# Attention of a two-layer mixer kernel: another order of VectorE's step, and keys before queries

## The chip, the cores and the metric

One Trainium2 chip, one of its cores. The metric is the device time of one execution in microseconds; three runs of the kernel before gave 2216.18, 2216.41 and 2216.81 us.

## The reference, cut to what matters

Two layers over 1152 tokens (1024 latent tokens, 128 prompt tokens), each with three branches; the change lies in the third, attention with 8 heads over low-rank keys and values:

```
q = (_rmsnorm(q_lat, w['q_norm_g']) @ w['w_q_up']).reshape(B, L, N_HEADS, QK_NOPE + QK_ROPE)
...
kv = (ckv_all @ w['w_kv_up']).reshape(B, Lk, N_HEADS, QK_NOPE + V_DIM)
k_nope, v = kv[..., :QK_NOPE], kv[..., QK_NOPE:]
...
s = jnp.einsum('bqhd,bkhd->bhqk', qblk, k, preferred_element_type=jnp.float32) * scale
p = jax.nn.softmax(s, axis=-1).astype(v.dtype)
return jnp.einsum('bhqk,bkhd->bqhd', p, v)
```

All is computed in float32 accuracy. TensorE gets each operand as a high part (rounded) and a low part (the rest), and a product of two such operands is three passes (`three_pass`, L1625 to L1627).

## The kernel before, in words

A layer runs through stages: norm, input projections, pooling and Fourier branches, attention, then gates, branch products and the output projection. Five engines work from five instruction streams that are written out by hand; semaphores are the only link between them, and each engine takes its own stream in order. TensorE's results go to eight PSUM banks by a fixed plan (`bank_plan`): in attention, banks 0 to 4 hold scores in turn, bank 5 holds the mixing of values (`mixed`), and banks 6 and 7 hold, alternately, the items of `attention_items`: turned probabilities and the products that make the next head's queries and keys. TensorE waits for a bank until the engines that read its last contents have counted it free (`pe_takes`).

Attention is 72 tiles per layer: 8 heads times 9 tiles of 128 queries. Tiles 0 to 7 of a head have 1152 keys in three parts of 384; tile 8 (the prompt) has one part of 128. A loop over steps s = 9h + j runs on all engines, each with its own order:

- TensorE (`PE_STEP`): three times in a step it turns a part of the probabilities of tile s - 1 (three transposes, L1817; with the last part one more, L1821, which turns the inverse sums), makes a part of the scores of tile s + 1 (L1625 to L1627), and a piece of the mixing of two tiles' turned probabilities with the values (L1842, L1843; `mix_slots`: pieces start in the second third of steps 3, 5 and 7 and of steps 0 and 2 of the next head). In the step for a prompt tile (j = 0) there is one turn only.
- At the end of TensorE's steps 1 to 6 of a head stands one item beside (`beside`): a product for the next head. Before, steps 1 to 3 make the query columns (two three-passes of 384 columns each) and steps 4 to 6 the keys (one three-pass each, of 512, 256 and 512 columns).
- ScalarE: ahead of each step the lift of a finished mixing (L869), then high parts of turned probabilities (L850, with the inverse sums, L857) and exponentials (L834) in turn; the high part of a query (L877) after the first third of the next step, the copy of a key product (L887) at the end of its own step.
- VectorE (`DVE_STEP`): the last maximum of tile s and its negative maximum (L1467, L1473), then the list quoted below: "beside" is the query value (PSUM times the rotation and scale, L1443), which frees its attention bank; "unmix" adds the two halves of a finished mixing (L1501) and frees bank 5; "low" is the low part of a turned group (L1480), which needs ScalarE's high part and frees its bank; "sum" makes the inverse sums. After step 7 of a head it makes the weights of the head after the next one (L1339 to L1357, for heads 2 to 7).
- GpSimd: low parts of queries (L1083), both parts of keys (L1094, L1096), the products of the mixing with its gate (L1109, L1112).

```
PE_STEP = (("turn", 0), ("score", 0), ("mix", 0), ("turn", 1), ("score", 1), ("mix", 1),
           ("turn", 2), ("score", 2), ("mix", 2))
DVE_STEP = (("beside", 0), ("unmix", 0), ("low", 0), ("sum", 0), ("max", 0), ("low", 1),
            ("max", 1), ("low", 2))
BESIDE_STEPS = (1, 2, 3, 4, 5, 6)
```

The first score of a head (tile 0, part 0, made in step 8 of the head before) waits for the low part of query columns 0 and for all three key splits (`scores`, waits on `q_low` and `k_low`). A key's copy and a query's value use the same buffer in SBUF (`ktmp` lies on `qtmp`), so the one waits until the other has been split; which waits for which follows from the order of queries and keys. SyncE's loads of the first gate weights go to space that the query's and key's low inputs held, and wait for the last item beside.

Of the kernel before, what the change touches and what calls it, by code (L numbers as in the profile page):

```python
# [35 lines left out]
HEADS = 8  # L36
# [150 lines left out]
def score_item(m, c):  # L187
# [7 lines left out]
STEPS = TILES + 3  # L195
PE_STEP = (("turn", 0), ("score", 0), ("mix", 0), ("turn", 1), ("score", 1), ("mix", 1),
           ("turn", 2), ("score", 2), ("mix", 2))
DVE_STEP = (("beside", 0), ("unmix", 0), ("low", 0), ("sum", 0), ("max", 0), ("low", 1),
            ("max", 1), ("low", 2))
GATE_STEPS = (TILES - TT + 2, TILES - TT + 4)  # L200
BESIDE_STEPS = (1, 2, 3, 4, 5, 6)
# [45 lines left out]
def beside(s):  # L247

    h, j = divmod(s, TT)
    if j in BESIDE_STEPS and h + 1 < HEADS:  # L250
        n = BESIDE_STEPS.index(j)
        return [("qk"[n // 3], h + 1, n % 3)]
    return []


def attention_items():

    order = [(kind, 0, i) for kind in "kq" for i in range(3)]
    for s in range(STEPS):
        if 1 <= s <= TILES:  # L260
            order += [("t", s - 1, g) for g in range(parts(s - 1))]
        order += beside(s)
    return {key: n for n, key in enumerate(order)}


def hybrid_step(nc, x_prompt, x_sample, cache_ckv, cache_krope, c, c_ctx, norm_g, w_mod, b_mod, w_in,
# [137 lines left out]
    def S(name):  # L404
        if name not in sems:
            sems[name] = nc.alloc_semaphore(name)
        return sems[name]
# [5 lines left out]
    attn = attention_items()  # L413

    def item(l, phase, n):
        first, banks, start = plan[(l, phase)]
        return first + n % banks, start[n % banks] + n // banks
# [8 lines left out]
    def filled(eng, l, phase, n):  # L426

        b, use = item(l, phase, n)
        eng.wait_ge(bank_full[b], use + 1)
        return b  # L430

    def read_out(eng, l, phase, n):

        b, use = item(l, phase, n)
        eng.wait_ge(bank_free[b], use + 1)
# [45 lines left out]
    for n, (srcs, _, _) in enumerate(units):  # L481
        arrivals[n % 4] += 16 * len(srcs)
        arrived_at.append(arrivals[n % 4])
# [5 lines left out]
    def raw_unit(n):  # L489

        if n in in_place:
            return ws_raw[:, in_place[n], 1]
        return raw[:, n % 4, :, 0:units[n][0][0][2].shape[-1]]
    split_no = {u: k for k, (u, _, _) in enumerate(split_plan)}
    split_k = {key: split_no[n] for key, n in unit_at.items() if n in split_no}

# [19 lines left out]
    def load_units(sp, lo, hi):  # L516
        for n in range(lo, hi):
            srcs = units[n][0]
            if n >= 4:
                _, k, release = units[n - 4]  # L520
                if k is not None:
                    sp.wait_ge(S("split_low"), k + 1)
                elif len(release) == 1:
                    sp.wait_ge(S("mod_sum"), release[0])
                else:
                    filled(sp, *release)
            for k0, k1, src in srcs:
                sp.dma_start(raw_unit(n)[:, k0:k1, :], src).then_inc(raw_in[n % 4], 16)
# [38 lines left out]
    def _(sp):  # L567
# [26 lines left out]
        for l in range(DEPTH):  # L594
# [32 lines left out]
            filled(sp, l, "feat", 29)  # L627
            sp.dma_start(seq_dft[:], tab["seq_dft"]).then_inc(S("dft_in"), 16)
            sp.dma_start(chan_dft[:], tab["chan_dft"]).then_inc(S("dft_in"), 16)
            filled(sp, l, "attn", attn[("k", HEADS - 1, 2)])  # L630
            load_units(sp, unit_at[("gate", l, 0)], unit_at[("gate", l, 1)] + 1)
            for u in range(2):
                load_branch(sp, l, u)
# [51 lines left out]
    def _(act):  # L685
# [58 lines left out]
        for l in range(DEPTH):  # L744
# [126 lines left out]
            def beside_high(kind, h, i):  # L871
                if kind == "q":
                    sl = slice(i * CH, (i + 1) * CH)
                    read_out(act, l, "attn", attn[(kind, h, i)])
                    if h >= 2 and i == 0:
                        filled(act, l, "score", (h - 1) * (3 * TT - 2) - 1)
                    a.activation(qT[:, h % 2, 0, sl], qtmp[:, i % 2, :], ACT.Copy).then_inc(S("q_high"), 1)  # L877
                elif kind == "k":
                    b = filled(act, l, "attn", attn[(kind, h, i)])
                    c0, c1 = K_CHUNKS[i]  # L880
                    o = K_PLACES[i]
                    act.wait_ge(S("q_low"), (l * HEADS + h) * 3 + (3 if h else 0))
                    if i == 2:
                        act.wait_ge(S("k_low"), (l * HEADS + h) * 3 + 1)
                    elif l * HEADS + h:
                        act.wait_ge(S("k_low"), (l * HEADS + h) * 3)
                    a.activation(ktmp[0:NOPE, o:o + c1 - c0], PS[0:NOPE, b, 0:c1 - c0], ACT.Copy).then_inc(bank_free[b], 1)  # L887
# [11 lines left out]
            for i in range(3):  # L899
                beside_high("k", 0, i)  # L900
            values_high(0, 0)
            values_high(0, 1)
            for i in range(3):
                beside_high("q", 0, i)
            for s in range(STEPS):
                if s and mixed_in(s - 1):
                    lift(*mixed_in(s - 1))
                for c in range(3):
                    if turned(s - 1, c) is not None:
                        turned_high(s - 1, turned(s - 1, c))  # L910
                    if s < TILES and c < parts(s):
                        exps(s, c)
                    if c == 0 and s:
                        for it in beside(s - 1):
                            if it[0] == "q":
                                beside_high(*it)
                for it in beside(s):
                    if it[0] == "k":
                        beside_high(*it)
                if new_values(s):  # L920
                    values_high(*new_values(s))
                if s in GATE_STEPS:
                    split_high(("gate", l, GATE_STEPS.index(s)))
# [270 lines left out]
    def _(dve):  # L1194
# [87 lines left out]
        for l in range(DEPTH):  # L1282
# [151 lines left out]
            def query_values(h, i):  # L1434

                b = filled(dve, l, "attn", attn[("q", h, i)])
                n = (l * HEADS + h) * 3 + i
                if n > 1:
                    dve.wait_ge(S("q_low"), n - 1 if i else n)
                if i == 0:  # L1440
                    dve.wait_ge(S("k_low"), (l * HEADS + h) * 3 + (0 if h else 3))
                sl = slice(i * CH, (i + 1) * CH)
                v.tensor_tensor(qtmp[:, i % 2, :], PS[:, b, 0:CH], q_scale[:, sl], ALU.mult).then_inc(bank_free[b], 1)  # L1443

# [16 lines left out]
            for i in range(3):  # L1461
                query_values(0, i)
# [6 lines left out]
            def negmaxes(m):  # L1469
                dve.wait_ge(S("partmax"), l * HEADS * (3 * TT - 2) + score_item(m, parts(m) - 1) + 1)  # L1470
                if m >= 2:
                    read_out(dve, l, "score", score_item(m - 2, parts(m - 2) - 1))
                v.tensor_reduce(negmax[:, m % 2:m % 2 + 1], partmax[:, m % 2, 0:parts(m)], AX.X, ALU.max, negate=True)\  # L1473
                    .then_inc(S("negmax"), 1)
# [31 lines left out]
            for s in range(STEPS):  # L1506
                if s < TILES:
                    maxes(s, parts(s) - 1)
                    negmaxes(s)
                for what, c in DVE_STEP:  # L1510
                    if what == "sum" and 1 <= s <= TILES:
                        sum_inverses(s - 1)
                    if what == "unmix" and s and mixed_in(s - 1):
                        unmix(*mixed_in(s - 1))
                    if what == "beside" and s:
                        for kind, hh, i in beside(s - 1):
                            if kind == "q":
                                query_values(hh, i)
                    if what == "max" and s + 1 < TILES and c < parts(s + 1) - 1:
                        maxes(s + 1, c)  # L1520
                    if what == "low" and turned(s - 1, c) is not None:
                        turned_low(s - 1, turned(s - 1, c))
                h, j = divmod(s, TT)
                if j == 7 and h + 2 < HEADS:
                    head_weights(h + 2)
                    head_weights_low(h + 2)
# [56 lines left out]
            for ch, pieces in ((0, (0, 1, 2)), (1, (3, 4, 5)), (2, (6,))):  # L1583
                gated_product(3 * KF - 1, ch)
                n = 9 * KF - 3 + ch
# [9 lines left out]
            for p in range(3):  # L1595
                o0, o1 = OUT_COLS[p]
                for t in range(TT):
                    n = p * TT + t
# [374 lines left out]
```

## Time and profile before

| what | us |
|---|---|
| median of three runs | 2216.41 |
| the profiled execution's own time | 2216.42 |
| its span, first to last instruction | 2214.3 |
| TensorE matmul busy | 2133.8 |
| VectorE busy | 1074.1 |
| ScalarE busy | 887.3 |
| GpSimd busy | 732.0 |

The attention of layer 0 lies at about 302 to 617 us of the span, that of layer 1 at about 1380 to 1700. A row of the timeline gives start, duration, engine, line, operation, output and inputs, and in brackets the idle time of the engine ahead of it and what ended it; "issue" stands where the profile shows nothing that the engine waited for. PE is TensorE, DVE VectorE, ACT ScalarE, POOL GpSimd, SP SyncE.

### The profile page before, as it was taken

Reading aid. Unit: us, or ns where it says so; the run is one execution under the profiler, and the core shown is the slowest. Engines: PE = TensorE matmul, PEld = TensorE weight load, DVE = VectorE, ACT = ScalarE, POOL = GpSimd, SP = SyncE. Lnnn points to the kernel's source line nnn. Section 1 sums busy time; section 2 is a strip of 40 time slices with the busy share of each in tenths; the row PEclk is TensorE's granted clock in tenths of the full one; section 3 lists DMA queues with packets and bytes.
Section 4 is the critical chain, followed back from the end, with each engine's and each line's share of the span. In section 5 each row is a group of like instructions: output and inputs, shape, how many; then the busy total and the mean of one; then the engine's idle time right before and its main releaser. Section 6 shows DMA issues by size and latency. Waiting matters only on the chain.

```text
span 2214.3 us, 36107 instructions
## 1 busy us (share of the span) xinstructions
PE 2133.8 (96%) x13185; PEld 2033.8 (92%) x13185; DVE 1074.1 (49%) x2775; ACT 887.3 (40%) x2223; POOL 732.0 (33%) x656
## 2 busy tenths in 40 slices
PE   6999999999999999999999999999999999999997
PEld 4899888888899999999989998888888999999997
DVE  2441268888764668663162314888886111120213
ACT  2421267787831212113152214787787122111312
POOL 1323133443422234333441312343443123433242
PEclk9999999999999999999999999999999999999999
DMA  9811000000353333324255100000014111111232
GB/s 280 266 30 31 26 1 1 2 1 2 121 156 86 93 84 101 81 64 144 73 194 163 40 1 25 2 1 1 2 35 171 48 37 48 43 46 39 63 124 86
DMA packets 194622, 155.68 MB, mean 70 GB/s; under 512 B 8636, under 2 KB 186000, under 8 KB 193424
## 3 DMA queue, kind: packets, MB, share of 16 engines
q1 hardware_dynamic: 194448, 153.38, 22.6%
q8 instruction: 106, 1.74, 0.3%
q14 instruction: 68, 0.56, 0.1%
HBM read 124.89 MB, written 28.48 MB: 69 GB/s over the span
## 4 chain that ended last, share of the span: by engine, by line
PE 85%; DVE 6%; ACT 4%; issue 3%; DMA 1%; POOL 0%; SPq 0%; DVEq 0%; POOLq 0%; ACTq 0%
PE ps L1625 24%; PE ps L1627 23%; PE ps L1626 23%; PE ps L1817 5%; PE ps L1842 3%; PE ps L1843 2%; DVE partmax L1467 1%; DVE probsT L1480 1%; ACT probs L834 1%; PE ps L1635 1%; ACT probsT L850 1%; DMA raw<-in_w_mod 1%; PE ps L1860 1%; DVE xn_high L1226 1%; PE ps L1821 1%
## 5 line engine op out<-in xcount | busy, mean ns | idle before, releaser
L1625 PE MATMUL ps<-xn_high,split_br 128*128 128x384 f32 x1584 | 531.7, 336 | 0.0
L1627 PE MATMUL ps<-xn_high,split_br 128*128 128x384 f32 x1584 | 529.4, 334 | 0.0
L1626 PE MATMUL ps<-xn_low,split_br 128*128 128x384 f32 x1584 | 529.3, 334 | 0.0
L967 ACT ACTIVATE sigmoids<-ps 128x384 f32<-128x384 f32 x144 | 70.4, 492 | 613.1 <-PE ps L1627 613.1
L1009 POOL TENSOR_TENSOR split_br<-raw,split_br 128x1024 fp32r<-128x1024 f32 x82 | 198.0, 2416 | 320.4 <-ACT split_br L695 320.4
L1626 PEld LDWEIGHTS ps<-xn_low,split_br 128*128 128x128 f32 x1584 | 297.5, 188 | 0.0
L1625 PEld LDWEIGHTS ps<-xn_high,split_br 128*128 128x128 f32 x1584 | 297.4, 188 | 0.0
L1627 PEld LDWEIGHTS ps<-xn_high,split_br 128*128 128x128 f32 x1584 | 297.4, 188 | 0.0
L1480 DVE TENSOR_TENSOR probsT<-ps,probsT 128x384 fp32r<-128x384 f32 x384 | 213.3, 556 | 74.9 <-ACT sum_inv_rows L857 36.4
L834 ACT ACTIVATE probs<-ps,negmax 128x384 f32<-128x384 f32 (+1 forms) x400 | 229.7, 575 | 38.2 <-DVE negmax L1473 37.6
L850 ACT ACTIVATE probsT<-ps 128x384 fp32r<-128x384 f32 x384 | 188.8, 492 | 67.7 <-PE ps L1817 40.3
L1467 DVE TENSOR_REDUCE partmax<-ps 128x1 f32<-128x384 f32 (+1 forms) x400 | 212.1, 534 | 2.0 <-PE ps L1627 1.8
L1817 PE MATMUL ps<-ident,probs 128*128 128x128 f32 x1168 | 197.4, 276 | 7.6 <-DVE probsT L1480 3.7
L1161 POOL TENSOR_TENSOR merged<-merged,products 128x384 f32<-128x384 f32 x90 | 92.3, 1026 | 334.7 <-DVE products L1559 333.9
L1559 DVE TENSOR_TENSOR products<-ps,sigmoids 128x384 f32<-128x384 f32 x96 | 53.5, 557 | 292.8 <-PE ps L1627 240.2
L1625 PE MATMUL ps<-split_br,xn_high 128*128 128x256 f32 (+1 forms) x576 | 182.0, 316 | 5.3 <-DVE xn_low L1229 5.1
L1627 PE MATMUL ps<-split_br,xn_low 128*128 128x256 f32 (+1 forms) x576 | 178.7, 310 | 0.0
L1626 PE MATMUL ps<-split_br,xn_high 128*128 128x256 f32 (+1 forms) x576 | 178.7, 310 | 0.0
L1625 PE MATMUL ps<-kT,qT 128*128 128x384 f32 (+1 forms) x400 | 163.1, 408 | 12.1 <-issue 10.5
L1817 PEld LDWEIGHTS ps<-ident,probs 128*128 128x128 f32 x1168 | 132.0, 140 | 46.1 <-issue 39.9
L1842 PE MATMUL ps<-probsT,head_values 128*128 128x256 f32 x576 | 156.1, 291 | 16.5 <-DVE mixed_out L1501 16.5
L1843 PE MATMUL ps<-probsT,head_values 128*128 128x256 f32 x576 | 150.3, 281 | 0.0
(228 smaller groups left out, 4156.8 us busy)
## 6 DMA issues: line engine op xcount, KB each, us to landing
raw<-in_w_in SPq DMA_DIRECT2D x74, 512.0 KB, 4.0
raw<-in_w_mod SPq DMA_DIRECT2D x48, 512.0 KB, 5.3
park_high<-xn_high SPq DMA_DIRECT2D x6, 1536.0 KB, 6.2
park_low<-xn_low SPq DMA_DIRECT2D x6, 1536.0 KB, 10.6
xn_high<-park_high SPq DMA_DIRECT2D x2, 4608.0 KB, 15.9
rows<-in_x_sample SPq DMA_DIRECT2D x16, 512.0 KB, 6.9
raw<-in_w_out SPq DMA_DIRECT2D x16, 512.0 KB, 6.6
rows_mid<-rows SPq DMA_DIRECT2D x9, 512.0 KB, 2.6
```

Of the source, the lines that this page charges most:

```text
L834: a.activation((P0, P1)[m % 2][:, c * CH:c * CH + w], PS[:, b, 0:w], ACT.Exp, bias=negmax[:, m % 2:m % 2 + 1], accum_out=partsum[:, m % 2, ...
L850: ins = a.activation(turned_place(m, gg, 0), PS[:, b, 0:n * P].rearrange("p (k c) -> p k c", k=n), ACT.Copy)
L1009: g.tensor_tensor(d[:, 1], raw_unit(n), d[:, 0].bitcast(F32), ALU.subtract).then_inc(S("split_low"), 1)
L1161: g.tensor_tensor(Y[:, u % KF, sl], Y[:, u % KF, sl], prod[:, q % 2, :], ALU.add).then_inc(S("y_sum"), 1)
L1467: v.tensor_reduce(partmax[:, m % 2, c:c + 1], PS[:, b, 0:w], AX.X, ALU.max).then_inc(S("partmax"), 1)
L1480: v.tensor_tensor(turned_place(m, gg, 1), PS[:, b, 0:n * P].rearrange("p (k c) -> p k c", k=n), turned_place(m, gg, 0).bitcast(F32), ALU.s ...
L1625: mm(out, wh, xh, start=first, stop=False)
L1626: mm(out, wh, xl, start=False, stop=False)
L1627: return mm(out, wl, xh, start=False, stop=last)
L1817: ins = nc.tensor.transpose(PS[:, b, q * P:(q + 1) * P], (P0, P1)[m % 2][:, (3 * gg + q) * P:(3 * gg + q + 1) * P], ident[:])
L1842: mm(PS[:, b, 0:w], vhl, xh, start=(kt == 0 or gr == 4), stop=False)
L1843: ins = mm(PS[:, b, 0:w], vhl, xl, start=False, stop=last)
```

## The change

In VectorE's step, the low part of the first turned group is put ahead of the query value and of unmix. In a head's items beside, keys come first (steps 1 to 3) and queries second (steps 4 to 6). The waits on the shared buffer follow the new order: a key's copy waits for the query splits of the head before, a head's first query value for that head's own three key splits; SyncE's gate loads wait for the last query product in place of the last key product.

```
-DVE_STEP = (("beside", 0), ("unmix", 0), ("low", 0), ("sum", 0), ("max", 0), ("low", 1),
+DVE_STEP = (("low", 0), ("beside", 0), ("unmix", 0), ("sum", 0), ("max", 0), ("low", 1),
             ("max", 1), ("low", 2))
...
-        return [("qk"[n // 3], h + 1, n % 3)]
+        return [("kq"[n // 3], h + 1, n % 3)]
...
-            filled(sp, l, "attn", attn[("k", HEADS - 1, 2)])
+            filled(sp, l, "attn", attn[("q", HEADS - 1, 2)])
...
-                    act.wait_ge(S("q_low"), (l * HEADS + h) * 3 + (3 if h else 0))
+                    act.wait_ge(S("q_low"), (l * HEADS + h) * 3)
...
-                    dve.wait_ge(S("k_low"), (l * HEADS + h) * 3 + (0 if h else 3))
+                    dve.wait_ge(S("k_low"), (l * HEADS + h) * 3 + 3)
```

## Rows read from the trace of the kernel before

**Rows 1.** The page: busy us, share of the span, instructions

```profile
PE 2133.8 (96%) x13185; PEld 2033.8 (92%) x13185; DVE 1074.1 (49%) x2775; ACT 887.3 (40%) x2223; POOL 732.0 (33%) x656
```

**Rows 2.** TensorE's waits in the whole run: us in total, times, longest

```profile
PE ps L1842 <- DVE mixed_out L1501: 16.5, 34, 0.7
PE ps L1625 <- issue: 11.7, 16, 0.8
```

**Rows 3.** Windows: stretch, its length, busy us by engine, granted clock, DMA

```profile
45.00:60.00 15.00, 7.81 (x36) 6.09 (x35) 12.12 (x18) 10.34 (x18) 7.84 (x6) 0.53 0.93 322
302.00:617.00 315.00, 297.12 (x2010) 267.77 (x2009) 257.34 (x730) 252.35 (x757) 124.97 (x149) 1.00 0.08 27
```

**Rows 4.** Timeline of TensorE: first turns of steps 2, 5, 6, 7, 8 (head 3)

```profile
430.48 0.49 PE L1817 MATMUL ps<-ident,probs 128*128 128x128 f32 x3
...
444.51 0.52 PE L1817 MATMUL ps<-ident,probs 128*128 128x128 f32 x3
...
448.95 0.52 PE L1817 MATMUL ps<-ident,probs 128*128 128x128 f32 x3
...
453.51 0.52 PE L1817 MATMUL ps<-ident,probs 128*128 128x128 f32 x3
...
457.00 0.49 PE L1817 MATMUL ps<-ident,probs 128*128 128x128 f32 x3
```

**Rows 5.** Timeline of POOL, PE and DVE in step 8 of that head

```profile
456.89 1.26 POOL L1096 TENSOR_TENSOR kT<-key_value,kT 64x512 fp32r<-64x512 f32 x1
...
458.25 0.41 PE L1625 MATMUL ps<-kT,qT 128*128 128x384 f32 x1 [0.76 <-issue]
...
459.32 0.42 DVE L1357 SCALAR_TENSOR_TENSOR wq_head_low<-wq_raw,wq_head 128x16 fp32r<-128x16 f32 x4
...
460.76 0.52 PE L1817 MATMUL ps<-ident,probs 128*128 128x128 f32 x3 [0.19 <-DVE probsT L1480]
```

**Rows 6.** Timeline of DVE, ACT and PE in step 2

```profile
430.79 0.56 DVE L1443 TENSOR_TENSOR q_value<-ps,q_scale 128x384 f32<-128x384 f32 x1
...
431.01 0.49 ACT L850 ACTIVATE probsT<-ps 128x384 fp32r<-128x384 f32 x1 [0.52 <-PE ps L1817]
...
431.27 0.41 DVE L1501 TENSOR_TENSOR mixed_out<-ps,mixed_out 64x256 f32<-64x256 f32 x1
...
431.49 0.52 PE L1817 MATMUL ps<-ident,probs 128*128 128x128 f32 x3
...
431.60 0.56 DVE L1480 TENSOR_TENSOR probsT<-ps,probsT 128x384 fp32r<-128x384 f32 x1
...
432.08 0.14 DVE L1486 TENSOR_REDUCE rowsum<-partsum 128x1 f32<-128x3 f32 x1
...
432.37 0.23 PE L1842 MATMUL ps<-probsT_prompt,head_values 128*128 128x128 f32 x1
```

**Rows 7.** Timeline of DVE and PE in step 3: query value, second turn

```profile
435.20 0.56 DVE L1443 TENSOR_TENSOR q_value<-ps,q_scale 128x384 f32<-128x384 f32 x1
...
435.91 0.52 PE L1817 MATMUL ps<-ident,probs 128*128 128x128 f32 x3
```

**Rows 8.** Timeline of PE in step 4: turn, score, mixing; second turn; third turn, score

```profile
439.99 0.49 PE L1817 MATMUL ps<-ident,probs 128*128 128x128 f32 x3
440.23 0.42 PE L1625 MATMUL ps<-kT,qT 128*128 128x384 f32 x1
...
440.84 0.29 PE L1842 MATMUL ps<-probsT,head_values 128*128 128x256 f32 x1
...
441.08 0.49 PE L1817 MATMUL ps<-ident,probs 128*128 128x128 f32 x3
...
442.41 0.49 PE L1817 MATMUL ps<-ident,probs 128*128 128x128 f32 x3
...
442.77 0.42 PE L1625 MATMUL ps<-kT,qT 128*128 128x384 f32 x1
```

**Rows 9.** Timeline of ACT in step 5: the high part of the first turned group

```profile
445.52 0.49 ACT L850 ACTIVATE probsT<-ps 128x384 fp32r<-128x384 f32 x1
```

## The prediction, made before the changed kernel was run

> **What bounds the kernel now.** The page first: TensorE is busy 96% of the span [rows 1]. Matmuls overlap, so this share does not show how much room TensorE has; I read the starts of its instructions. Second, TensorE's waits: 16.5 us for the mixings' sum (the one bank that unmix frees), and 11.7 put down to "issue" [rows 2]. Third, the windows: in the attention of layer 0 VectorE works 257 of 315 us, TensorE 297 [rows 3], so here both are loaded. Fourth, the timeline of one head, by steps (step j is s = 9h + j; T0, T1, T2 are its groups of turns). From T0 to T0, steps 2 to 4 take 14.03 us together, step 5 4.44, step 6 4.56, step 7 3.49 [rows 4].
>
> What "issue" hides: GpSimd's last key split ends at 458.15 and TensorE's first score of the next head starts at 458.25, after 0.76 us of idling [rows 5]. That is the wait on k_low, once for each of the 14 heads that follow another: about 10.5 us.
>
> Step 2 is packed tightly [rows 6]. T0 starts at 430.48 [rows 4]; ScalarE's copy of it (high 0) starts 0.53 later and ends 1.02 after T0. Meanwhile VectorE does the query value (430.79 to 431.35) and unmix (from 431.27), and starts low 0 at 431.60, just when its input is there. T1 starts at 431.49, 0.14 after the query value's end; in step 3 at 435.91 after 435.76 [rows 7]. Undelayed, T1 follows T0 by 1.09 with one tile of mixing (0.24) between [rows 8], so by 0.86 without. In step 2, which has none there, it came at 1.01. So **the query value frees the bank that T1 needs**. The code agrees: attention's items alternate between two banks, a step with an item beside has four of them, so the item beside of step s shares its bank with T1 of step s + 1.
>
> **Part 1, low 0 first.** VectorE now waits for ScalarE's copy before it may touch the query value or unmix. From T0 on, T1 starts after 0.53 (to the copy) + 0.49 (copy) + 0.10 (431.50 to 431.60) + 0.48 (start of low 0 to the next start, 431.60 to 432.08) + 0.56 (query value) + 0.14 = 2.30 us. In the 0.48 the next instruction starts 0.08 before low 0 ends [rows 6]. The Trainium skill (VectorE: DVE Perf Modes, The DRAIN you can't avoid) says that the next operation does not start until the pipe of the one before has emptied; with the full 0.56, T1 would come at 2.38, and 42 such waits would add 3.4 us to the sum. The row decides for 0.48.
>
> **Part 2, keys ahead of queries.** Keys are now made at the ends of steps 1 to 3, queries at the ends of 4 to 6, their VectorE values in steps 5 to 7. A score, three matmuls of 384 columns, takes about 0.53 and 0.08 to the next kind [rows 8]; by that a query product (six) takes 1.05 and the key products (512, 256, 512 columns) 0.70, 0.35, 0.70. The products are the same in number, so only their places and the waits change. The k_low wait goes: splits end in step 4. The first query's split ends in step 6 and is needed in step 8, the last is needed six tiles into the next head; in between POOL's queue has only two products with the gate, so nothing. Query value 0 now waits for all three key splits, a step after they end: nothing, and the key copy's wait for the head's own queries goes, also nothing. SP's gate loads wait for the last query instead of the last key, in the same step, and the first gate split is five steps (over 18 us) later: nothing, and without that cover at most a step, under 5 us.
>
> **The sum, for each of the 14 heads that make a next one.**
> Step 5: T1 at 2.30, to the mixing 0.86, to T2 0.47, to the last score 0.36, to the mixing 0.61, three tiles 0.71, query product 1.05: 6.36, before 4.44: +1.92.
> Step 6: T1 at 2.30, then 3.59 in the same way with one tile at the end: 5.89, before 4.56: +1.33.
> Step 7 (one short score): unmix ends 0.42 + 0.05 after it starts at 2.08, mixing at 2.56, two tiles, T2, three tiles: end at 4.15, before 3.49: +0.66.
> Sum +3.91; the stalls at T1 alone are 1.44, 1.21 and 1.44. 14 x 3.91 = 54.7.
> Steps 1 to 4: step 1 has the shorter product, but the next T0 waits for low 2: -0.15. In step 2 the key copy and the lift now stand ahead of high 0, as in step 5 of before, where the copy starts 1.01 after T0 [rows 9]; behind low 0, unmix ends at 2.50 and the mixing comes at 2.55 instead of 1.89: +0.50. Step 3 ends with a key instead of a query and has no query value, but its mixing is 0.2 late: -0.44. Step 4 ends with a query: +0.16. Together +0.07. In heads 2, 4 and 6 a copy of head values of about 1 us stands there as well: I take +1.0, between 0 and 2. In head 0 no mixing waits: -1.1. So 6 x 0.07 + 6 x 1.0 - 2 x 1.1 = +4.2.
> Steps 8 and 0: VectorE is the bound. It makes head weights until 459.74, only then comes to the next maximum and low 0, and T2 starts at 460.76 [rows 5], with or without the wait for keys. **The 0.76 us that part 2 removes comes back as a wait for low 0** in 12 of 14 cases, and low 2 ahead of the weights is 0.17 late (+2.0); in head 6, which makes no weights, 0.74 is won (-1.5).
> Head 7 has no items beside and pays at four unmix steps (2, 3, 5, 7) about 0.55 each, between 0 and 0.8: +4.4 for two layers.
> 54.7 + 4.2 + 2.0 - 1.5 + 4.4 = **+63.8 us**. The profiled execution took 2216.42 us (span 2214.3, and 2.1 around it), 0.01 above the median; the stages behind attention are TensorE's own chain, so the delay passes through: **2280 us**. Its own range is 2262 to 2294: 42 stalls by 0.1 each way (4), even heads (6), head 7 (4), steps 1 to 4 (4).
>
> **Rivals.**
> 1. Only unmix is late; T1 does not stall, because its bank is free earlier than I read. Then step 5 takes 5.27, step 6 4.69, step 7 3.7: +1.2 a head instead of +3.9, and 16.4 + 9.1 = +25: 2242 us. Against it: the 0.14 and 0.15 of [rows 6, 7]. Chance 0.08.
> 2. Faster. If VectorE came to steps 5 to 7 later than 1.1 us after T0, low 0 would find its input ready and the new order would only permute work; the key wait (10.5) and the delays of T1 in steps 2 and 3 (0.15 each, 28 times, 4) would go, and head weights would be the next to show: 2202 us. For it: VectorE is late at the border of heads [rows 5]. Against it: in step 2 it starts the query value 0.31 after T0 [rows 6]. The point from which it decides is 1.1. Chance 0.05.
> 3. Nothing to measure: TensorE's stalls let VectorE catch up, so that the old waits shrink as much. These are 28 us in all [rows 2], against some 58 at T1; even all of them would not do. Chance 0.03.
> 4. The clock. Between 45 and 60 us TensorE stood idle about half the time and its granted clock was 0.53, mostly the 1.2 GHz level; in attention it is 1.00, 2.4 GHz [rows 3], with idle pieces of 0.76 [rows 5]. The new pieces are 1.2 to 1.4, three in a row of steps. If the clock fell behind them, the 9.5 us of work after T1 in steps 5 to 7 would double in 14 heads: +133 more, 2413 us. The Trainium skill (TensorE: Matmul & The Clock Gate, The HAM clock gate) has the lower level as the default, lifted by activity; by it this could happen, and no row here shows a fall after pieces of this length. Chance 0.02.
>
> **How the numbers follow.** The forecast has 0.82. The range, 2240 to 2296, takes its own range with 2 us more above, and reaches down to rival 1; rivals 2 to 4 and tails are left out, under 0.2. About 0.2% (4 us) is what a measurement of this kernel can tell from no change. Faster by more than that: rival 2, 0.05. Within: rival 3, 0.03. Slower by more: 0.82 + 0.08 + 0.02 = 0.92.
>
> **What would show it.** Right: in steps 5, 6 and 7 T1 starts about 2.3 after T0, behind a query value, 42 times, some 58 us as a new line of TensorE's waits; VectorE waits for high 0 ahead of low 0 there; "issue" is gone, and at the border T2 waits the longer for low 0; a head takes some 44 us instead of 40. Wrong: T1 at 0.9 to 1.1 in those steps (rivals 1 and 2), old waits that vanish (3), or a granted clock below 1 in attention (4).

## The result, and the profile after

The changed kernel took 2282.47 us (median of four runs, 2280.97 to 2282.69), the kernel before 2216.61 beside it: a ratio of 1.0296, 95% interval 1.0278 to 1.0314. The forecast was 2280, range 2240 to 2296.

The page after. Each engine is busy for nearly as long as before (within 1%), and the span is 66 us longer:

```profile
span 2280.8 us, 36107 instructions
...
PE 2129.4 (93%) x13185; PEld 2038.0 (89%) x13185; DVE 1070.7 (47%) x2775; ACT 893.8 (39%) x2223; POOL 731.1 (32%) x656
```

So the time goes into waits and not into work. TensorE's waits after (us in total, times, longest), the counterpart of [rows 2]:

```profile
PE ps L1817 <- DVE q_value L1443: 53.5, 42, 1.5
PE ps L1842 <- DVE mixed_out L1501: 34.8, 38, 1.8
PE ps L1817 <- DVE probsT L1480: 17.8, 28, 0.9
...
PE ps L1625 <- issue: 1.2, 2, 0.6
```

The first line is new: 42 waits (14 heads times three queries) of a group of turns for a query value. "issue", 11.7 us before, is down to 1.2: the wait for keys is gone. The waits for the mixings' sum have doubled, and those for a low part went from 3.7 to 17.8.

Step 5 of head 3, one of the 42, in the timeline of three engines (start, duration):

```profile
457.85 0.49 PE L1817 MATMUL ps<-ident,probs 128*128 128x128 f32 x3
...
458.06 0.15 DVE L1473 TENSOR_REDUCE negmax<-partmax 128x1 f32<-128x3 f32 x1
...
458.38 0.49 ACT L850 ACTIVATE probsT<-ps 128x384 fp32r<-128x384 f32 x1 [0.51 <-PE ps L1817]
...
458.97 0.56 DVE L1480 TENSOR_TENSOR probsT<-ps,probsT 128x384 fp32r<-128x384 f32 x1 [0.76 <-ACT probsT L850]
459.44 0.55 DVE L1443 TENSOR_TENSOR q_value<-ps,q_scale 128x384 f32<-128x384 f32 x1
460.02 0.43 DVE L1501 TENSOR_TENSOR mixed_out<-ps,mixed_out 64x256 f32<-64x256 f32 x1
...
460.14 0.52 PE L1817 MATMUL ps<-ident,probs 128*128 128x128 f32 x3 [1.28 <-DVE q_value L1443]
...
464.22 0.49 PE L1817 MATMUL ps<-ident,probs 128*128 128x128 f32 x3
```

VectorE has its negative maximum at 458.21 and then sits idle for 0.76 us ahead of low 0, where before it did the query value and unmix [rows 6]. The query value starts 0.47 behind low 0, and T1 0.15 after its end: 2.29 us after T0, where the forecast had 2.30. T0 to T0 is 6.37, where it had 6.36.

Summed over both layers, from the starts of each step's first turn (before and after, the same way as [rows 4]):

| part | predicted us | measured us |
|---|---|---|
| step 5, 14 heads | +26.9 | +26.7 |
| step 6, 14 heads | +18.6 | +18.9 |
| step 7, 14 heads | +9.2 | +11.6 |
| steps 1 to 4, heads 1, 3, 5 | +0.4 | +2.0 |
| steps 1 to 4, heads 2, 4, 6 | +6.0 | +8.0 |
| steps 1 to 4, head 0 | -2.2 | -1.9 |
| border (steps 8 and 0), heads 0 to 5 | +2.0 | -3.6 |
| border, head 6 | -1.5 | -2.0 |
| head 7 | +4.4 | +5.6 |
| sum | +63.8 | +65.3 |

### The profile page after: what moved, and what is told of

The parts are those of the page before. It is cut to its first block, busy times and chain, and to the rows that moved or that the text cites. A ratio compares the mean times of both kernels' runs of the same rounds, so it can differ in the third digit from the quotient of the medians.

```text
span 2280.8 us, 36107 instructions
## 1 busy us (share of the span) xinstructions
PE 2129.4 (93%) x13185; PEld 2038.0 (89%) x13185; DVE 1070.7 (47%) x2775; ACT 893.8 (39%) x2223; POOL 731.1 (32%) x656
## 4 chain that ended last, share of the span: by engine, by line
PE 81%; DVE 8%; issue 5%; ACT 5%; DMA 1%; POOL 0%; SPq 0%; DVEq 0%; POOLq 0%; ACTq 0%
PE ps L1625 22%; PE ps L1627 22%; PE ps L1626 22%; PE ps L1817 5%; PE ps L1842 3%; PE ps L1843 2%; ACT probsT L850 2%; DVE probsT L1480 2%; DVE partmax L1467 1%; DVE q_value L1443 1%; PE ps L1635 1%; DVE mixed_out L1501 1%; PE ps L1860 1%; DMA raw<-in_w_mod 1%; PE ps L1821 1%
## 5 line engine op out<-in xcount | busy, mean ns | idle before, releaser
L1817 PE MATMUL ps<-ident,probs 128*128 128x128 f32 x1168 | 197.1, 276 | 72.5 <-DVE q_value L1443 53.5
L1817 PEld LDWEIGHTS ps<-ident,probs 128*128 128x128 f32 x1168 | 136.9, 141 | 101.4 <-issue 95.9
L1559 DVE TENSOR_TENSOR products<-ps,sigmoids 128x384 f32<-128x384 f32 x96 | 53.5, 557 | 292.7 <-PE ps L1627 240.2
L1842 PE MATMUL ps<-probsT,head_values 128*128 128x256 f32 x576 | 157.0, 293 | 18.9 <-DVE mixed_out L1501 18.6
```

What stands on the lines that cost most here:

```text
L1817: ins = nc.tensor.transpose(PS[:, b, q * P:(q + 1) * P], (P0, P1)[m % 2][:, (3 * gg + q) * P:(3 * gg + q + 1) * P], ident[:])
L1842: mm(PS[:, b, 0:w], vhl, xh, start=(kt == 0 or gr == 4), stop=False)
```

## The experiments

The theory is that of the prediction: the loss lies in T1's bank, which a query value frees, and that now stands behind low 0 in VectorE's order. Rival A says that it is part 2's, queries in steps 5 to 7 being too much for VectorE there; rival B that it is all unmix behind low 0. Four kernels take the two parts and the three operations apart.

**Keys first alone** (the changed kernel with VectorE's old order):

```
-DVE_STEP = (("low", 0), ("beside", 0), ("unmix", 0), ("sum", 0), ...
+DVE_STEP = (("beside", 0), ("unmix", 0), ("low", 0), ("sum", 0), ...
```

> Part 2 alone: keys ahead of queries, VectorE's step in its old order (query value, unmix, low 0). Theory (the loss is the bank that T1 needs, freed by a query value that stands behind low 0): the 42 waits of TensorE's turns for a query value (53.5 us after the change) fall under 5 us in all, steps 5, 6 and 7 take about 4.9, 4.7 and 3.2 us, and the time is about 2211 us, between 2206 and 2218. Rival A (the loss is part 2's: queries in steps 5 to 7 overload VectorE just ahead of the head weights, in whatever order): 2250 us or more. Rival B (the loss is unmix behind low 0): as the theory here.

Measured: 2213.16 us, ratio 0.9984 (0.9975 to 0.9993), a little under the kernel before. Steps 5, 6 and 7 take 5.10, 4.68 and 3.2. Its waits:

```profile
PE ps L1817 <- DVE probsT L1480: 18.8, 41, 0.8
PE ps L1842 <- DVE mixed_out L1501: 16.4, 26, 0.7
...
PE ps L1817 <- DVE q_value L1443: 2.9, 14, 0.2
```

Rival A falls: with queries in the same late steps the wait for them is 2.9 us in all. Of the line for low parts, 18.8, some 8 are waits at the border of heads, where the key wait was (10.7 are left in the kernel below that has keys first and the weights off the border).

**Low 0 first alone** (the kernel before with the new VectorE order):

```
-DVE_STEP = (("beside", 0), ("unmix", 0), ("low", 0), ("sum", 0), ...
+DVE_STEP = (("low", 0), ("beside", 0), ("unmix", 0), ("sum", 0), ...
```

> Part 1 alone: low 0 ahead of the query value and unmix, queries still made in steps 1 to 3. Theory: the waits of turns for a query value move to steps 2, 3 and 4, T1 again about 2.3 us after T0, 42 times, over 45 us in all; the issue wait of 0.75 at heads' borders stays; about 2288 us, between 2275 and 2300. Rival A: near 2217 us, nothing new in TensorE's waits. Rival B: only the waits for the mixings' sum grow, by some 20 us: about 2240.

Measured: 2302.63 us, ratio 1.039 (1.0376 to 1.0404).

```profile
PE ps L1817 <- DVE q_value L1443: 54.2, 42, 1.8
PE ps L1842 <- DVE mixed_out L1501: 48.0, 50, 1.7
PE ps L1625 <- issue: 13.5, 15, 1.0
```

The 42 waits are there again, now in steps 2 to 4 (5.48, 6.39 and 5.75 in head 1, before 4.28, 5.21 and 4.52). The time is 3 us above the range: I had not given the waits for the mixings' sum their full growth, from 16.5 to 48.0. Alone, part 1 costs 86 us and part 2 gives 4; together they cost 66, so part 2 takes some 16 us off part 1's cost.

**Query value back ahead of low 0, unmix behind it:**

```
-DVE_STEP = (("low", 0), ("beside", 0), ("unmix", 0), ("sum", 0), ...
+DVE_STEP = (("beside", 0), ("low", 0), ("unmix", 0), ("sum", 0), ...
```

> The changed kernel with the query value put back ahead of low 0, unmix still behind it. Theory: T1's waits for a query value go (under 5 us), those for the mixings' sum stay near the 34.8 us of the changed kernel (20 to 40); about 2238 us, between 2228 and 2250. Rival A: as the changed kernel, near 2282. Rival B: nearly as the changed kernel, over 2270.

Measured: 2247.4 us, ratio 1.0141 (1.0125 to 1.0156).

```profile
PE ps L1842 <- DVE mixed_out L1501: 43.6, 52, 1.8
PE ps L1817 <- DVE probsT L1480: 16.5, 24, 0.9
...
PE ps L1817 <- DVE q_value L1443: 2.9, 14, 0.2
```

The one wait goes and 35 us with it; the other grows to 43.6, a little over what was expected. Nearly all of the growth, 8.5 us, stands in step 7, where the changed kernel waits at T1 instead: there the late unmix was hidden behind that stall. Rival B, over 2270, falls.

**Unmix between low 0 and the query value,** which makes the query value later still in steps 5 and 7, and only there:

```
-DVE_STEP = (("low", 0), ("beside", 0), ("unmix", 0), ("sum", 0), ...
+DVE_STEP = (("low", 0), ("unmix", 0), ("beside", 0), ("sum", 0), ...
```

> The changed kernel with unmix between low 0 and the query value, so that the query value comes later where there is an unmix (steps 5 and 7) and at the same time where there is none (step 6). Theory: T1 comes about 2.7 us after T0 in steps 5 and 7 and stays at 2.3 in step 6; waits for a query value rise from 53.5 to about 65 us; about 2292 us, between 2284 and 2300. Rival A: as the changed kernel, 2282. Rival B: faster than the changed kernel, as unmix is earlier by 0.5 us: about 2265.

Measured: 2304.09 us, ratio 1.0392 (1.0378 to 1.0407). The waits, and windows: attention of layer 0, then two pieces of head 2's step 7 (the granted clock is the third number from the end):

```profile
PE ps L1817 <- DVE q_value L1443: 65.7, 42, 2.1
PE ps L1842 <- DVE mixed_out L1501: 34.1, 34, 1.8
```

```profile
302.00:638.00 336.00, 283.87 (x1883) 260.95 (x1882) 237.90 (x687) 239.91 (x707) 116.09 (x143) 0.96 0.06 21
...
426.00:430.40 4.40, 2.57 (x20) 2.42 (x19) 2.75 (x8) 2.93 (x9) 0.93 (x2) 1.00 0.01 2
430.60:433.80 3.20, 3.20 (x18) 3.20 (x17) 1.48 (x7) 2.20 (x7) 1.69 (x2) 0.50 0.00 0
```

The dose works as expected: step 6 keeps 5.90, step 5 goes from 6.37 to 6.7 (head 2) and 6.97 (head 3), and the waits for a query value to 65.7, where about 65 was expected. The time is 4 us over the range, and the windows show why: TensorE's granted clock fell to 0.5 (1.2 GHz) 15 times in the two attentions. One fall came after the wait of 1.83 us in step 7 of head 2; that step then took 5.79, and in head 0 of layer 1, where the clock did not fall, 4.60. Over the stage the clock was 0.96. This is what the prediction's rival 4 names, in a kernel that stalls more, and in short falls instead of all the work after T1.

Two more kernels test the term that the forecast had with the wrong sign, the border of heads, and one the second stall by itself.

**Keys first, and head weights off the border** (VectorE's old order, keys first, and weights made in two pieces where it had idle time):

```
-                if j == 7 and h + 2 < HEADS:
+                if j == 3 and h + 2 < HEADS:
                     head_weights(h + 2)
-                    head_weights_low(h + 2)
+                if j == 0 and 0 < h < HEADS - 1:
+                    head_weights_low(h + 1)
```

> Keys first, VectorE's old order, and the head weights taken off the border of heads: their high parts after step 3, their low parts after step 0 of the next head. Theory (at the border VectorE's weights are the bound, so that the gain of the key wait shows only without them): the stretch from the first turn of step 8 to the next head's prompt turn falls from 6.85 to 7.08 us to about 6.05, as in head 6, which makes no weights; 12 times 0.9, some 11 us: about 2203 us, between 2198 and 2208. Rival: the border is bound by the lift or by turns, and the weights fit beside: 2210 to 2215 us.

Measured: 2202.4 us, ratio 0.9929 (0.9916 to 0.9942): the fastest here, below both kernels. The stretch from step 8's first turn to the prompt turn is 6.04 to 6.14 in heads 0 to 6. In step 8 of head 3 T2 comes 2.42 us after T0. The three groups of turns there (this file has one line more, so L1817 is L1818):

```profile
454.28 0.49 PE L1818 MATMUL ps<-ident,probs 128*128 128x128 f32 x3
...
455.38 0.49 PE L1818 MATMUL ps<-ident,probs 128*128 128x128 f32 x3
...
456.70 0.49 PE L1818 MATMUL ps<-ident,probs 128*128 128x128 f32 x3
```

**Head weights off the border of the kernel before,** keys still second:

```
-                if j == 7 and h + 2 < HEADS:
+                if j == 5 and h + 2 < HEADS:
                     head_weights(h + 2)
-                    head_weights_low(h + 2)
+                if j == 0 and 0 < h < HEADS - 1:
+                    head_weights_low(h + 1)
```

> The kernel before with the head weights taken off the border (high parts after step 5, low parts after step 0), keys still second. Theory: the key wait of 0.75 us stays at all borders (issue 10 us or more), the stretch from step 8 to the prompt turn falls only to head 6's 6.98 us from 7.35 and 7.48: about 2211 us, between 2207 and 2215. Rival (the weights alone were the bound, and the key wait only stood beside them): the border falls to about 6.1 us, as with keys first, 2203 us. Rival (the weights cost nothing): 2216 to 2217.

Measured: 2212.84 us, ratio 0.9979 (0.997 to 0.9988).

```profile
PE ps L1626 <- issue: 11.8, 16, 0.8
```

The key wait stays whole, T2 of step 8 in head 3 is at 3.42 (459.98 after 456.56). So T2 after T0 in that step is 3.76 before [rows 4, 5], 3.42 without weights, 3.35 with keys first (458.84 after 455.49), and 2.42 with both: two delays that run side by side, and each hides most of the other. Each change alone gives about 4 us of time, both 14.7. Counted at the twelve borders that have weights, moving the weights gives 4.3, keys first 5.4 and both 15.9; and the 5.4 are not the key wait itself, but weights that became cheaper (the table in the next section).

**Unmix back to the head of the step,** low 0 still ahead of the query value:

```
-DVE_STEP = (("low", 0), ("beside", 0), ("unmix", 0), ("sum", 0), ...
+DVE_STEP = (("unmix", 0), ("low", 0), ("beside", 0), ("sum", 0), ...
```

> The changed kernel with unmix put back to the head of VectorE's step: unmix, low 0, query value. Theory: the waits of turns for a query value stay (42 times, 50 to 55 us, T1 at 2.3 us after T0 in steps 5 to 7), those for the mixings' sum fall from 34.8 to about 17: about 2266 us, between 2258 and 2274. Rival B (all of the loss is unmix behind low 0): near 2217.

Measured: 2260.95 us, ratio 1.0194 (1.018 to 1.0208).

```profile
PE ps L1817 <- DVE q_value L1443: 53.5, 42, 1.5
PE ps L1842 <- DVE mixed_out L1501: 16.5, 26, 0.7
```

The stall at T1 keeps its 53.5 us to the tenth, and the waits for the mixings' sum are back at the 16.5 of before. From keys first alone, low 0 ahead of the query value costs 48 us, ahead of unmix 34, ahead of both 69: each stall hides a part of the other.

## Why the prediction was right, and where it was not

- **T1 and its bank.** Right in place and size: 42 waits, 53.5 us (forecast some 58), T1 2.29 after T0; the start of the query value 0.47 behind that of low 0 bears out the row of before (0.48), not the full length of the operation. Shown by three kernels that leave queries late and change only VectorE's order: the waits go with the query value ahead of low 0 (twice) and grow with it further behind.
- **Unmix behind low 0.** Right in place (steps 2 and 3, head 7), a little short in size: heads 1, 3 and 5 +2.0 for +0.4, head 7 +5.6 for +4.4, heads 2, 4 and 6 +8.0 for +6.0, of which 1.5 is the clock (below).
- **Step 7** was sized at 4.15 and took 4.28 in even and 4.39 in odd heads. Of the difference 0.11 is the odd heads' unmix (last section); the turns after the late mixing came 0.57 instead of 0.47 behind it.
- **The border: the step that failed.** The prediction had the 0.76 us of the key wait come back whole as a wait for low 0, with 0.17 more for a later low 2: +2.0 in 12 heads. Measured was -3.6. The wait for low 0 is there (0.84 us, below), and VectorE works without a gap from low 2 to low 0, so the key wait did come back. What failed is the price of VectorE's weights, which the sum took as fixed, and the late low 2. Means of the twelve borders with weights, in step 8:

| us | before | after | keys first alone |
|---|---|---|---|
| T0 to the start of low 2 | 0.24 | 0.25 | 0.39 |
| cast of the weights (L1339), start to next start | 0.47 | 0.57 | 0.28 |
| their subtraction (L1352), start to next start | 0.70 | 0.28 | 0.28 |
| all the rest up to T2 | 2.34 | 2.35 | 2.35 |
| T0 to T2 | 3.75 | 3.45 | 3.29 |

Low 2 is not late after the change; the cast is 0.10 dearer and the subtraction 0.42 cheaper (why, in the last section), together -0.30, and 12 times that is the -3.6. In head 2 low 0 comes right behind weights and maximum, and T2 0.14 after its end:

```profile
432.02 0.36 DVE L1352 TENSOR_TENSOR wq_head_low<-wq_raw,wq_head 128x192 fp32r<-128x192 f32 x1
...
433.04 0.56 DVE L1480 TENSOR_TENSOR probsT<-ps,probsT 128x384 fp32r<-128x384 f32 x1
...
433.74 0.52 PE L1817 MATMUL ps<-ident,probs 128*128 128x128 f32 x3 [0.84 <-DVE probsT L1480]
```

- **The clock.** The prediction gave it a chance of 0.02 as the main cost, and it was not that. But it did fall for a moment once in each layer's attention, in step 3 of head 2, which took 5.78 instead of the 5.04 of heads 4 and 6: 1.5 us of the 65 in two falls. In step 2, ahead of the fall, TensorE had waited 1.82 us for the mixings' sum; heads 4 and 6 have that wait too, and no fall. The window of the one in layer 0:

```profile
402.60:405.80 3.20, 2.97 (x13) 2.50 (x12) 2.11 (x7) 2.31 (x8) 2.58 (x3) 0.50 0.00 0
```

- **Luck.** The terms that missed nearly cancel: step 7 was 2.4 us too low, steps 1 to 4 with head 7 about 5 too low, the border 5.6 too high. That the sum came out nearer than its parts is luck.
- **The range.** Its four terms (4, 6, 4, 4) add up to 18 us, which gives 2262 below, but 2298 and not 2294 above. The measured 2282.47 lies inside either way.

## What to carry to other kernels

An engine that takes its stream in order should do first what has its input already, and last the operation that waits for another engine: then the other work fills the time of that wait. Ahead of a reordering, look for which bank each operation frees and who takes it next; here the name of the operation (a query for the next head) told nothing of its being on the way of this tile's turns. And where a wait is removed, look for what runs beside it: here two delays at one border hid each other, and only both changes together gave most of the time back.

## What the runs showed of the hardware

An instruction of VectorE, the subtraction of L1352, takes 0.78 us where GpSimd's product with the sums (L1109) runs beside it, and 0.36 where nothing does. Its durations (shortest, median, longest) before and after:

```profile
L1352 DVE TENSOR_TENSOR wq_head_low<-wq_raw,wq_head x16: 344/775/784, 278.0 to 1618.6; 128x192 fp32r<-128x192 f32 x16
```

```profile
L1352 DVE TENSOR_TENSOR wq_head_low<-wq_raw,wq_head x16: 348/358/360, 278.2 to 1678.8; 128x192 fp32r<-128x192 f32 x16
```

L1352 and GpSimd's row beside it before, and GpSimd's row after:

```profile
458.62 0.78 DVE L1352 TENSOR_TENSOR wq_head_low<-wq_raw,wq_head 128x192 fp32r<-128x192 f32 x1
...
458.41 0.78 POOL L1109 TENSOR_TENSOR branch<-sum_inv_rows,branch 64x256 f32<-64x256 f32 x1 [0.26 <-POOL kT L1096]
```

```profile
430.82 0.73 POOL L1109 TENSOR_TENSOR branch<-sum_inv_rows,branch 64x256 f32<-64x256 f32 x1
```

Before, the key split kept GpSimd until 458.15 and pushed that product onto the subtraction; after, the product ends at 431.55, ahead of the subtraction's 432.02. It runs beside the cast (L1339, from 431.06) instead, which has one input in SBUF and slows as well: its median is 0.54 before, where the key split runs beside it, 0.62 after, and 0.28 with keys first alone, where the product is nearly done when it starts. The Trainium skill (GPSIMD Engine Reference, Specifications) lists contention for SBUF with VectorE instructions that are in a 2-port perf mode or have two SBUF inputs. L1352 has two, and its rows agree; in which mode the cast ran, no row here shows. What an engine off the path does can thus price an instruction on it.

The instruction after a query value starts 0.47 after it in even heads (428.10 after 427.63) and 0.58 in odd ones (460.02 after 459.44), though both rows are 64x256: unmix works on rows 0 to 63 in even heads and on 64 to 127 in odd ones. The Trainium skill (VectorE: DVE Perf Modes, Two Vector instructions with no wait between them) has an instruction that starts in another group of partitions than the last one wait for that one's end; the 0.03 us after the end, at 459.99, agrees with it.
